# A softmax spread over three engines: GpSimd multiplies by the reciprocal sums, VectorE copies every other unit's transposed probabilities, and a pair's value products are issued in one run

## The chip, the cores and the metric

The kernel runs on one core of a Trainium2 chip. The core has a matrix engine (TensorE, PE in the profile), whose weight loads the profile lists apart as PEld, and three engines for everything else: VectorE (DVE), ScalarE (ACT) and GpSimd (POOL). SyncE (SP) issues most of the transfers from the chip's memory. Each engine works through its own list of instructions in order and waits on semaphores that other engines raise. Matrix products land in PSUM, from which DVE and ACT copy them to SBUF; POOL appears in this kernel only on SBUF operands. The metric is the time of one execution on the device, in microseconds (us): before the change 1459.74, the median of three runs from 1459.05 to 1462.82.

## The reference

Two layers of a diffusion backbone over 640 tokens: 128 prompt tokens and 512 latent tokens. Each layer normalises, projects, runs attention beside a pooling mixer, projects out, and then runs a gated MLP with a width-3 convolution. The change is inside the attention, which is

```python
def block_attention(q, k, v):
    ...
    def one_block(qi):
        s = jnp.einsum('bqkgd,bskd->bkgqs', qi.astype(jnp.float32), kf) * scale
        p = jax.nn.softmax(s, axis=-1)
        return jnp.einsum('bkgqs,bskd->bqkgd', p, vf).astype(q.dtype)
    ob = lax.map(one_block, qb)
```

There are 8 heads of 64 features and 2 key heads. Queries come in blocks of 128. The prompt's block reads 128 keys. Each of the four latent blocks reads 640: 128 cached ones and the 512 latent ones.

## The kernel before

The attention is cut into units of one head and one block of 128 queries: 40 units a layer, 80 in all. They are numbered 0 to 39 in a layer. Of every ten, eight read 640 keys (here called full units) and two neighbours read 128 (short units). The short ones are units 0 and 1, 14 and 15, 24 and 25, 34 and 35. Two neighbours, even and odd, form a pair: the two heads whose outputs share one tile.

A unit i passes through these steps, each on one engine, with the letters that the prediction uses:

- S(i), PE, L1779: the scores, two products for each stretch of keys, into one of two PSUM buffers (`pair0` or `pair1`, by parity). S(i) waits until unit i-2 has left that buffer, which is when its exponential is done.
- the maximum (DVE, L1273) and its negative scaled (DVE, L1279).
- the exponential with a running sum (ACT, L852), into `prob[i % 3]`, one of three SBUF buffers. These are the two halves of `sq` and `v_feat`, so the profile shows those names.
- the reciprocal of the sum (DVE, L1285), and the multiply of the 128x640 probabilities by it (DVE, L1287).
- T(i), PE, L1792: five 128x128 transposes (one for a short unit) into `pair2`. There is one such PSUM buffer, so T(i) waits until unit i-1 has been copied out of it.
- the copy of the transposed probabilities from PSUM to SBUF (ACT, L865), into one of four places, two in `prob_t` and two in `tree`.
- W, PE, L1821: probabilities times values, for the two units of a pair side by side. It is issued in two parts, in two turns of the loop: 12 matmul records (`part` 0) and 8 (`part` 1) for a full pair.

When a group of pairs is done, ACT moves its output (L869) and DVE takes the remainder (L976); the output projection (L1403) waits for those. The order of each engine's list is written out by hand: one loop over i on each engine, with the steps of several units interleaved. On PE turn i issues a part of W, then S(i+2), then T(i-1). On DVE turn i handles the maximum of unit i and the reciprocal of unit i-1. On ACT turn i handles the exponential of unit i and the copy of unit i-2. POOL has no work in the attention loop; its list goes from the rotary products (L587 to L590) to clearing `ssum` (L517).

Of the kernel before, what the change touches and what calls it, by code (L numbers as in the profile page):

```python
# [17 lines left out]
ALU = mybir.AluOpType  # L18
# [3 lines left out]
P = 128  # L22
# [39 lines left out]
def build(nc, x_prompt, x_sample, cache_k, cache_v, c, c_ctx, w_mod, b_mod, norm1_g, w_in,  # L62
# [4 lines left out]
    T = TP + TS  # L67
# [67 lines left out]
    with ExitStack() as ctx:  # L135
# [3 lines left out]
        def sem(name):  # L139
            return ctx.enter_context(nc.semaphore(name))  # L140
# [149 lines left out]
        s_qs_hi, s_qs, s_ks_hi, s_ks = sem("query_hi"), sem("query_split"), sem("key_hi"), sem("keys_split")  # L290
        s_first, s_const0 = [sem(f"first_loaded{i}") for i in range(8)], sem("ident_loaded")
        s_s, s_max, s_neg, s_exp, s_rec, s_prob = sem("scores_done"), sem("max_ready"), sem("neg_max_ready"), sem("exp_done"), sem("reciprocal_ready"), sem("prob_ready")
        s_pt, s_pte, s_o, s_ohi, s_olo = sem("prob_transposed"), sem("prob_t_ready"), sem("head_done"), sem("o_hi"), sem("o_lo")
        s_ctr, s_tap, s_silu = sem("conv_centre"), sem("conv_tap"), sem("silu_ready")
        s_act, s_ahi, s_alo = sem("act_ready"), sem("act_hi_ready"), sem("act_lo_ready")
        s_y, s_yt, s_ye, s_yn = sem("y_gained"), sem("y_transposed"), sem("y_copied"), sem("y_normed")
# [211 lines left out]
        def _(pool):  # L508
# [33 lines left out]
            for L in range(DEPTH):  # L542
# [38 lines left out]
                for e in range(NE):  # L581
# [7 lines left out]
                    pool.wait_ge(s_rp, 2 * E + 2)  # L589
                    pool.tensor_tensor(tgt, tgt, rope[:, 1, :], ALU.add).then_inc(s_qk, 1)  # L590

                clear_sum(2 * L + 1)
                for m in range(NK - 2):
                    add_squares(2 * L + 1, m)
# [23 lines left out]
        def _(act_e):  # L618
# [140 lines left out]
            for L in range(DEPTH):  # L759
# [85 lines left out]
                for i in range(NU + 4):  # L845
                    if i < NU:
                        un = L * NU + i
                        nkeys = P if UNITS[i][0] == 0 else T
                        act_e.wait_ge(s_neg, un + 1)
                        if i >= 3:  # L850
                            act_e.wait_ge(s_pt, un - 2)
                        act_e.activation(prob[i % 3][:, 0:nkeys], lin[i % 2][:, 0:nkeys], ACT.Exp,  # L852
                                         bias=small[:, i % 3, 0:1], scale=rq_of(0, i),
                                         accum_out=small[:, i % 3, 1:2]).then_inc(s_exp, 1)
                        if i in (0, 1):
                            q_hi(3, (i,))
                        if i in (3, 4):
                            q_hi(NQ, (i - 3,))
                    if 2 <= i < NU + 2:
                        j = i - 2  # L860
                        nkeys = P if UNITS[j][0] == 0 else T
                        act_e.wait_ge(s_pt, L * NU + j + 1)
                        if j >= 4:
                            act_e.wait_ge(s_o, L * NU + j - 3)
                        act_e.activation(prob_place[j % 4][:, 0:nkeys], pair[2][:, 0:nkeys], ACT.Copy).then_inc(s_pte, 1)  # L865
                    if i - 4 in GROUP_END:
                        src, dst = o_place(GROUP_END[i - 4])
                        act_e.wait_ge(s_o, L * NU + i - 3)
                        act_e.activation(in_hi[dst], src, ACT.Copy).then_inc(s_ohi, 1)  # L869
# [96 lines left out]
        def _(dve):  # L966
# [211 lines left out]
            for L in range(DEPTH):  # L1178
# [85 lines left out]
                for g in range(NPOOL):  # L1264
                    pool_low(g)
                    if g == 1:
                        q_recip()
                for i in range(NU + 1):
                    if i < NU:
                        un = L * NU + i  # L1270
                        nkeys = P if UNITS[i][0] == 0 else T
                        dve.wait_ge(s_s, un + 1)
                        dve.tensor_reduce(small[:, i % 3, 3:4], lin[i % 2][:, 0:nkeys], AX_X, ALU.max).then_inc(s_max, 1)  # L1273
                        dve.wait_ge(s_max, un + 1)
                        if i >= 3:
                            dve.wait_ge(s_exp, un - 2)
                        if i == 0:
                            dve.wait_ge(s_nrq, L + 1)
                        dve.tensor_tensor(small[:, i % 3, 0:1], small[:, i % 3, 3:4], rq_of(1, i), ALU.mult)\  # L1279
                           .then_inc(s_neg, 1)  # L1280
                    if i > 0:
                        un, j = L * NU + i - 1, (i - 1) % 3
                        nkeys = P if UNITS[i - 1][0] == 0 else T
                        dve.wait_ge(s_exp, un + 1)
                        dve.reciprocal(small[:, j, 2:3], small[:, j, 1:2]).then_inc(s_rec, 1)  # L1285
                        dve.wait_ge(s_rec, un + 1)
                        dve.tensor_scalar(prob[j][:, 0:nkeys], prob[j][:, 0:nkeys],  # L1287
                                          small[:, j, 2:3], None, ALU.mult).then_inc(s_prob, 1)
                    if i in (2, 3):
                        q_low(3, (i - 2,))  # L1290
                    if i in (4, 5):
                        q_low(NQ, (i - 4,))
                    if i - 5 in GROUP_END:
                        o_low(L, GROUP_END[i - 5])
# [102 lines left out]
        def _(pe):  # L1397
# [307 lines left out]
            for L in range(DEPTH):  # L1705
# [77 lines left out]
                def transpose_prob(i):  # L1783
                    un = L * NU + i
                    pe.wait_ge(s_prob, un + 1)
                    if i > 0:
                        pe.wait_ge(s_pte, un)
                    else:
                        pe.wait_ge(s_val, L + 1)
                        pe.wait_ge(s_kout, L + 1)  # L1790
                    for kt in range(1 if UNITS[i][0] == 0 else NT):
                        ins = pe.transpose(pair[2][:, kt * P:(kt + 1) * P], prob[i % 3][:, kt * P:(kt + 1) * P], ident)  # L1792
                    ins.then_inc(s_pt, 1)

                def weigh_pair(i, part):

                    b, h = UNITS[i]
                    pos = i // (NH + 2)  # L1800
                    un = L * NU + i
                    g = h // GRP
                    pe.wait_ge(s_pte, un + 2)
                    if b == 0:

                        if pos > 0:
# [7 lines left out]
                            pe.wait_ge(s_qsd, 2 * (L + 1))  # L1814
                        c = (pos % 2) * 512 + h // 2 * P
                    nkt = 1 if b == 0 else NT
                    for kt in range(min(nkt, 3)) if part == 0 else range(3, nkt):
                        vv = val[:, 0, g * HD:(g + 1) * HD] if b == 0 else \
                            past[:, 1, g * HD:(g + 1) * HD] if kt == 0 else val[:, kt, g * HD:(g + 1) * HD]
                        for side in range(2):  # L1820
                            ins = pe.matmul(pair[3][side * HALF:(side + 1) * HALF, c:c + P], vv,  # L1821
                                            prob_place[(i + side) % 4][:, kt * P:(kt + 1) * P],
                                            start=kt == 0, stop=kt == nkt - 1)
                            if kt == nkt - 1:
                                ins.then_inc(s_o, 1)
# [5 lines left out]
                keep_busy(2, spare)  # L1831
                scores(1)
                keep_busy(4, spare)
                for i in range(NU + 4):
                    if i >= 4:
                        weigh_pair(i - 4 - i % 2, i % 2)
                    if i + 2 < NU:
                        scores(i + 2)
                    if i in (2, 3):
                        keep_busy(2, spare)  # L1840
                    if 1 <= i <= NU:
                        transpose_prob(i - 1)
# [87 lines left out]
```

## Time and profile before

| what | value |
|---|---|
| median of three runs | 1459.74 us (1459.05 to 1462.82) |
| profiled execution, its own time | 1462.87 us |
| its span, first to last instruction | 1459.8 us |
| PE busy | 1423.2 us (97%) |
| DVE busy | 907.5 us (62%) |
| ACT busy | 528.9 us (36%) |
| POOL busy | 392.1 us (27%) |
| attention of layer 0 | 139.9 to 220.3 us of the span |
| attention of layer 1 | 836.0 to 917.4 us of the span |

The shares are averages over stages with different limits. The attention is two stretches of some 80 us, 11% of the span, and what a change in it is worth has to be read there. A timeline row gives start, length, engine, line and operation, output and input with their shape, a count, and in brackets the idle time before it with what ended it. The length of a matmul row includes its way through the array, so the step from one row's start to the next is the time that PE gives to it.

### The profile page before, as it was taken

Reading aid. Unit: us, or ns where it says so; the run is one execution under the profiler, and the core shown is the slowest. Engines: PE = TensorE matmul, PEld = TensorE weight load, DVE = VectorE, ACT = ScalarE, POOL = GpSimd, SP = SyncE. Lnnn points to the kernel's source line nnn. Section 1 sums busy time; section 2 is a strip of 40 time slices with the busy share of each in tenths; the row PEclk is TensorE's granted clock in tenths of the full one; section 3 lists DMA queues with packets and bytes.
Section 4 is the critical chain, followed back from the end, with each engine's and each line's share of the span. In section 5 each row is a group of like instructions: output and inputs, shape, how many; then the busy total and the mean of one; then the engine's idle time right before and its main releaser. Section 6 shows DMA issues by size and latency. Waiting matters only on the chain.

```text
span 1459.8 us, 25284 instructions
## 1 busy us (share of the span) xinstructions
PE 1423.2 (97%) x10031; PEld 1368.6 (94%) x10031; DVE 907.5 (62%) x1438; ACT 528.9 (36%) x791; POOL 392.1 (27%) x265
## 2 busy tenths in 40 slices
PE   7998999999999999999999999999999999999997
PEld 4888779999999999999999977999999999999997
DVE  3646877898876569795875788259844323444333
ACT  3325872442321122323142678234332112332322
POOL 0154001134441015343214700123423101323321
PEclk9999999999999999999999999999999999999999
DMA  9642004344444334345413200133322222222321
GB/s 344 217 172 78 1 2 135 97 130 129 130 144 152 115 96 156 103 130 157 132 55 88 62 2 1 45 102 116 115 72 83 80 69 73 72 72 72 100 60 72
DMA packets 190718, 147.04 MB, mean 101 GB/s; under 512 B 4256, under 2 KB 178984, under 8 KB 188584
## 3 DMA queue, kind: packets, MB, share of 16 engines
q1 hardware_dynamic: 189152, 144.27, 31.4%
q10 hardware_dynamic: 1480, 1.57, 0.3%
q8 instruction: 61, 1.00, 0.3%
q14 instruction: 25, 0.20, 0.0%
HBM read 142.94 MB, written 2.88 MB: 100 GB/s over the span
## 4 chain that ended last, share of the span: by engine, by line
PE 86%; DVE 8%; ACT 2%; issue 2%; DMA 1%; SPq 0%; POOL 0%; DVEq 0%; ACTq 0%
PE pair L1403 67%; PE pair L1419 6%; PE pair L1779 3%; PE pair L1821 3%; PE pair L1792 2%; DVE mod_acc L1009 1%; DVE in_lo L1075 1%; PE pair L1586 1%; DVE norm_t L1065 1%; DVE w_lo L986 1%; DVE conv L1325 1%; DVE small L1273 1%; DMA mod_acc<-in_w_mod_dram 1%; PE pair L1633 1%; DMA xin<-in_x_sample_dram 1%
## 5 line engine op out<-in xcount | busy, mean ns | idle before, releaser
L1403 PE MATMUL pair<-in_hi,w_hi 128*128 128x384 f32 x1728 | 396.1, 310 | 0.2
L1403 PE MATMUL pair<-in_lo,w_hi 128*128 128x384 f32 x1728 | 393.9, 309 | 0.0
L1403 PE MATMUL pair<-in_hi,w_lo 128*128 128x384 f32 x1728 | 393.8, 309 | 0.0
L1325 DVE SCALAR_TENSOR_TENSOR conv<-pair,vec,conv 128x127 f32<-128x127 f32 x352 | 168.7, 541 | 193.4 <-ACT conv L893 193.1
L1403 PEld LDWEIGHTS pair<-in_hi,w_hi 128*128 128x128 f32 x1728 | 264.1, 188 | 5.4 <-issue 3.0
L1403 PEld LDWEIGHTS pair<-in_lo,w_hi 128*128 128x128 f32 x1728 | 264.2, 188 | 0.0
L1403 PEld LDWEIGHTS pair<-in_hi,w_lo 128*128 128x128 f32 x1728 | 264.1, 188 | 0.0
L602 POOL TENSOR_TENSOR silu_a<-silu_a,conv 128x640 f32<-128x640 f32 x44 | 113.0, 2568 | 534.2 <-DVE conv L1325 534.2
L893 ACT ACTIVATE conv<-pair,vec 128x640 f32<-128x640 f32 x88 | 77.8, 886 | 407.6 <-PE pair L1403 405.4
L986 DVE TENSOR_TENSOR w_lo<-w_raw,w_hi 128x1024 fp32r<-128x1024 f32 (+1 forms) x148 | 197.6, 1335 | 41.3 <-ACT w_hi L624 40.8
L624 ACT ACTIVATE w_hi<-w_raw 128x1024 fp32r<-128x1024 f32 (+1 forms) x82 | 96.9, 1182 | 315.8 <-PE pair L1403 286.2
L1009 DVE SCALAR_TENSOR_TENSOR mod_acc<-mod_raw,cond,mod_acc 128x1024 f32<-128x1024 f32 x112 | 180.0, 1652 | 0.0
L1142 DVE SCALAR_TENSOR_TENSOR x<-pair,mod,x 128x128 f32<-128x128 f32 x80 | 40.3, 545 | 169.1 <-PE pair L1403 169.1
L1403 PE MATMUL pair<-act_hi,w_hi 128*128 128x384 f32 x616 | 140.5, 309 | 0.0
L1403 PE MATMUL pair<-act_hi,w_lo 128*128 128x384 f32 x616 | 140.3, 309 | 0.0
L1403 PE MATMUL pair<-act_lo,w_hi 128*128 128x384 f32 x616 | 140.2, 309 | 0.0
L526 POOL TENSOR_TENSOR ssum<-ssum,sq 128x640 f32<-128x640 f32 x24 | 49.1, 2047 | 316.2 <-ACT sq L648 316.2
L1403 PEld LDWEIGHTS pair<-act_lo,w_hi 128*128 128x128 f32 x616 | 94.0, 188 | 0.0
L1403 PEld LDWEIGHTS pair<-act_hi,w_hi 128*128 128x128 f32 x616 | 94.0, 188 | 0.0
L1403 PEld LDWEIGHTS pair<-act_hi,w_lo 128*128 128x128 f32 x616 | 94.0, 188 | 0.0
L606 POOL TENSOR_TENSOR act_lo<-silu_a,act_hi 128x640 f32 x44 | 84.4, 1919 | 7.5 <-POOL act_hi L604 7.5
L639 ACT ACTIVATE w_hi<-w_raw 128x1024 fp32r<-128x1024 f32 x64 | 67.2, 1050 | 0.0
(198 smaller groups left out, 1794.8 us busy)
## 6 DMA issues: line engine op xcount, KB each, us to landing
w_raw<-in_w_up_dram SPq DMA_DIRECT2D x88, 512.0 KB, 3.7
mod_raw<-in_w_mod_dram SPq DMA_DIRECT2D x64, 512.0 KB, 4.3
w_raw<-in_w_down_dram SPq DMA_DIRECT2D x32, 704.0 KB, 4.6
w_raw<-in_w_in_dram SPq DMA_DIRECT2D x20, 512.0 KB, 3.9
w_first<-in_w_mod_dram SPq DMA_DIRECT2D x8, 1024.0 KB, 14.1
w_raw<-in_w_out_dram SPq DMA_DIRECT2D x16, 512.0 KB, 4.2
mod_raw<-in_w_mod_dram SPq DMA_DIRECT2D x4, 1024.0 KB, 6.4
mod_acc<-in_w_mod_dram SPq DMA_DIRECT2D x4, 1024.0 KB, 7.2
```

Source lines behind the costliest of these rows:

```text
L526: pool.tensor_tensor(ssum[:, :], ssum[:, :], sq_slot(m), ALU.add).then_inc(s_ss, 1)
L602: pool.tensor_tensor(silu_a[:, :], silu_a[:, :], conv[:, 1, :], ALU.mult).then_inc(s_act, 1)
L606: pool.tensor_tensor(act_lo[:, j, :], silu_a[:, :], act_hi[:, j, :].bitcast(F32), ALU.subtract).then_inc(s_alo, 1)
L624: act_e.activation(w_hi[:, s, 0:nk, :], w_raw[:, s, 0:nk, :], ACT.Copy).then_inc(s_whi, 1)
L639: act_e.activation(w_hi[:, s, 0:nk, :], w_raw[:, s, 0:nk, :], ACT.Copy).then_inc(s_whi, 1)
L893: act_e.activation(conv[:, s, :], up_result(g, j, s), ACT.Identity, bias=v(L, V_CONVB, s * NF + g * FG + j), scale=v(L, V_TAP[1], s * NF + ...
L986: dve.tensor_tensor(w_lo[:, s, 0:nk, :], w_raw[:, s, 0:nk, :], w_hi[:, s, 0:nk, :].bitcast(F32), ALU.subtract).then_inc(s_wlo, 1)
L1009: dve.scalar_tensor_tensor(out=mod_acc[:, ci, :], in0=mod_raw[:, s, :], scalar=cond[:, ci, ds(k, 1)], in1=mod_acc[:, ci, :], op0=ALU.mult, ...
L1325: ins = dve.scalar_tensor_tensor(out=conv[:, s, d0:d1], in0=up_result(g, j, s)[:, d0 + sh:d1 + sh], scalar=v(L, V_TAP[t], s * NF + g * FG ...
L1403: ins = pe.matmul(dst[:, a:e], w[:, s, k, :], rhs[:, kk, a:e], start=first and r == 0, stop=last and r == 2)
L1419: ins = pe.matmul(dst[:, a:e], w, rhs[:, a:e], start=start, stop=stop)
L1779: ins = pe.matmul(lin[i % 2][:, oc:oc + n], q_st[:, h, b * P:(b + 1) * P], kk[:, h // GRP, kc:kc + n], start=r == 0, stop=r == 1)
```

## The change

Four things change in the attention loop.

1. The multiply by the reciprocal moves from DVE to POOL (new L598), in place, on the same three buffers, for all units.
2. The copies of the transposed probabilities are shared out: ACT keeps those of even units, DVE takes those of odd units. PE's wait for a free transpose buffer alternates between the two semaphores.
3. W of a pair is issued in one run of 20 matmul records in the even turns, instead of 12 and 8 in two turns.
4. In DVE's turn i the copy of unit i-3 stands behind the maximum, the negative and the reciprocal of that turn.

The diff, cut to its core:

```diff
+                for i in range(NU):
+                    un = L * NU + i
+                    nkeys = P if UNITS[i][0] == 0 else T
+                    pool.wait_ge(s_rec, un + 1)
+                    pool.tensor_scalar(prob[i % 3][:, 0:nkeys], prob[i % 3][:, 0:nkeys], small[:, i % 3, 2:3], None,
+                                       ALU.mult).then_inc(s_prob, 1)
...
-                    if 2 <= i < NU + 2:
+                    if 2 <= i < NU + 2 and i % 2 == 0:
                         j = i - 2
                         nkeys = P if UNITS[j][0] == 0 else T
                         act_e.wait_ge(s_pt, L * NU + j + 1)
...
-                for i in range(NU + 1):
+                for i in range(NU + 3):
...
-                    if i > 0:
+                    if 0 < i <= NU:
                         un, j = L * NU + i - 1, (i - 1) % 3
-                        nkeys = P if UNITS[i - 1][0] == 0 else T
                         dve.wait_ge(s_exp, un + 1)
                         dve.reciprocal(small[:, j, 2:3], small[:, j, 1:2]).then_inc(s_rec, 1)
-                        dve.wait_ge(s_rec, un + 1)
-                        dve.tensor_scalar(prob[j][:, 0:nkeys], prob[j][:, 0:nkeys],
-                                          small[:, j, 2:3], None, ALU.mult).then_inc(s_prob, 1)
+                    if i >= 4 and i % 2 == 0:
+
+                        j = i - 3
+                        nkeys = P if UNITS[j][0] == 0 else T
+                        dve.wait_ge(s_pt, L * NU + j + 1)
+                        if j >= 4:
+                            dve.wait_ge(s_o, L * NU + j - 3)
+                        dve.tensor_copy(prob_place[j % 4][:, 0:nkeys], pair[2][:, 0:nkeys]).then_inc(s_ptd, 1)
...
                     pe.wait_ge(s_prob, un + 1)
                     if i > 0:
-                        pe.wait_ge(s_pte, un)
+                        pe.wait_ge(*((s_pte, (un + 1) // 2) if i % 2 == 1 else (s_ptd, un // 2)))
...
-                    pe.wait_ge(s_pte, un + 2)
+                    pe.wait_ge(s_pte, un // 2 + 1)
+                    pe.wait_ge(s_ptd, un // 2 + 1)
...
-                    for kt in range(min(nkt, 3)) if part == 0 else range(3, nkt):
+                    for kt in range(nkt):
...
-                for i in range(NU + 4):
-                    if i >= 4:
-                        weigh_pair(i - 4 - i % 2, i % 2)
+                for i in range(NU + 3):
+                    if i >= 4 and i % 2 == 0:
+                        weigh_pair(i - 4)
```

DVE's list in the steady part of the attention of layer 0, before: two turns, each with the maximum, the negative, the reciprocal and the multiply of `sq` or `v_feat` (L1287).

```order
L1273 TENSOR_REDUCE small<-pair1 128x1 [waits scores_done]
L1279 TENSOR_TENSOR small<-small,rq 128x1 [waits exp_done,max_ready]
L1285 RECIPROCAL small<-small 128x1 [waits exp_done]
L1287 TENSOR_SCALAR v_feat<-v_feat,small 128x640 [waits reciprocal_ready]
L1273 TENSOR_REDUCE small<-pair0 128x1 [waits scores_done]
```

The same place now: an odd turn, an even turn and the start of the next. L1301 is the new copy.

```order
L1282 TENSOR_REDUCE small<-pair1 128x1 [waits scores_done]
L1288 TENSOR_TENSOR small<-small,rq 128x1 [waits exp_done,max_ready]
L1293 RECIPROCAL small<-small 128x1 [waits exp_done]
L1282 TENSOR_REDUCE small<-pair0 128x1 [waits scores_done]
L1288 TENSOR_TENSOR small<-small,rq 128x1 [waits exp_done,max_ready]
L1293 RECIPROCAL small<-small 128x1 [waits exp_done]
L1301 COPY tree<-pair2 128x640 [waits head_done,prob_transposed]
L1282 TENSOR_REDUCE small<-pair1 128x1 [waits scores_done]
```

The multiply is gone from DVE, and in every even turn a copy out of `pair2` stands between that turn's reciprocal and the next maximum.

PE's list at the same place, before: T of one unit, the 8-record part of W (`prob_t` times `val`), S of the unit two further on, T of the next.

```order
L1792 MATMUL pair2<-cst,sq 128x128 [waits prob_t_ready,prob_ready]
L1792 MATMUL pair2<-cst,sq 128x128 x4
L1821 MATMUL pair3<-prob_t,val 64x128 [waits prob_t_ready]
L1821 MATMUL pair3<-prob_t,val 64x128 x3
L1779 MATMUL pair1<-k_hi,q_st 128x384 [waits query_split,exp_done]
L1779 MATMUL pair1<-k_lo,q_st 128x384
L1779 MATMUL pair1<-k_hi,q_st 128x256
L1779 MATMUL pair1<-k_lo,q_st 128x256
L1792 MATMUL pair2<-cst,v_feat 128x128 [waits prob_t_ready,prob_ready]
```

PE's list now, from T of an odd unit to the run of W behind T of the next, even unit (L1805 is T, L1792 is S, L1834 is W, of which the profile counts two records for each product in this list).

```order
L1805 MATMUL pair2<-cst,sq 128x128 [waits prob_t_even_copied,prob_ready]
L1805 MATMUL pair2<-cst,sq 128x128 x4
L1792 MATMUL pair1<-k_hi,q_st 128x384 [waits query_split,exp_done]
L1792 MATMUL pair1<-k_lo,q_st 128x384
L1792 MATMUL pair1<-k_hi,q_st 128x256
L1792 MATMUL pair1<-k_lo,q_st 128x256
L1805 MATMUL pair2<-cst,v_feat 128x128 [waits prob_t_odd_copied,prob_ready]
L1805 MATMUL pair2<-cst,v_feat 128x128 x4
L1834 MATMUL pair3<-tree,past 64x128 [waits prob_t_odd_copied,prob_t_even_copied]
L1834 MATMUL pair3<-tree,past 64x128
L1834 MATMUL pair3<-tree,val 64x128 x8
```

Between T of an odd unit and T of the even unit behind it there is now S alone, where a part of W stood as well. All of W stands behind T of the even unit.

## Rows read from the trace of the kernel before

**Rows 1.** Page, chain that ended last: shares of the span by line.

```profile
PE pair L1403 67%; PE pair L1419 6%; PE pair L1779 3%; PE pair L1821 3%; PE pair L1792 2%; DVE mod_acc L1009 1%; DVE in_lo L1075 1%; PE pair L1586 1%; DVE norm_t L1065 1%; DVE w_lo L986 1%; DVE conv L1325 1%; DVE small L1273 1%; DMA mod_acc<-in_w_mod_dram 1%; PE pair L1633 1%; DMA xin<-in_x_sample_dram 1%
```

**Rows 2.** Windows: us, busy PE, PEld, DVE, ACT, POOL; PE clock, DMA share, GB/s.

```profile
139.90:220.30 80.40, 74.41 (x672) 60.28 (x670) 63.81 (x172) 61.93 (x132) 0.00 (x0) 1.00 0.01 2
836.00:917.40 81.40, 75.42 (x678) 61.24 (x677) 63.80 (x172) 62.28 (x132) 0.20 (x1) 1.00 0.01 2
```

**Rows 3.** Timeline of PE, units 22 to 24: start, length, operation.

```profile
181.35 0.44 PE L1779 MATMUL pair<-k_hi,q_st 128*128 128x384 f32 x1
...
182.68 0.66 PE L1821 MATMUL pair<-prob_t,val 128*64 128x128 f32 x8
183.26 0.45 PE L1779 MATMUL pair<-k_hi,q_st 128*128 128x384 f32 x1
...
183.96 0.71 PE L1792 MATMUL pair<-cst,v_feat 128*128 128x128 f32 x5
184.60 0.44 PE L1821 MATMUL pair<-tree,past 128*64 128x128 f32 x4
...
185.40 0.39 PE L1779 MATMUL pair<-k_hi,q_st 128*128 128x256 f32 x1
```

**Rows 4.** Timeline of PE and DVE, from S of one unit to its negative.

```profile
199.38 0.44 PE L1779 MATMUL pair<-k_hi,q_st 128*128 128x384 f32 x1
...
200.27 0.82 DVE L1273 TENSOR_REDUCE small<-pair 128x1 f32<-128x640 f32 x1 [0.29 <-PE pair L1779]
...
201.13 0.16 DVE L1279 TENSOR_TENSOR small<-small,rq 128x1 f32<-128x1 f32 x1
201.21 0.15 DVE L1285 RECIPROCAL small<-small 128x1 f32<-128x1 f32 x1
```

**Rows 5.** Lines by shape, whole span: xcount, busy us, mean ns of one, idle before.

```profile
L1149 DVE COPY x<-pair 128x640 f32<-128x640 f32 x6 | 4.9, 825 | 16.1 <-PE pair L1662 16.1
L1287 DVE TENSOR_SCALAR sq<-sq,small 128x640 f32<-128x640 f32 x42 | 23.3, 554 | 1.5
L604 POOL CAST act_hi<-silu_a 128x640 f32 x44 | 45.6, 1036 | 7.3 <-POOL silu_a L602 7.3
L526 POOL TENSOR_TENSOR ssum<-ssum,sq 128x640 f32<-128x640 f32 x24 | 49.1, 2047 | 316.2 <-ACT sq L648 316.2
L602 POOL TENSOR_TENSOR silu_a<-silu_a,conv 128x640 f32<-128x640 f32 x44 | 113.0, 2568 | 534.2 <-DVE conv L1325 534.2
```

**Rows 6.** Timeline of PE and ACT at the end of layer 0's attention.

```profile
210.47 0.45 PE L1779 MATMUL pair<-k_hi,q_st 128*128 128x384 f32 x1
...
215.03 0.70 ACT L865 ACTIVATE prob_t<-pair 128x640 f32<-128x640 f32 x1
...
215.87 0.74 PE L1792 MATMUL pair<-cst,v_feat 128*128 128x128 f32 x5 [0.89 <-ACT prob_t L865]
...
219.03 0.44 PE L1821 MATMUL pair<-tree,past 128*64 128x128 f32 x4 [0.21 <-ACT tree L865]
...
220.27 0.45 PE L1403 MATMUL pair<-in_hi,w_hi 128*128 128x384 f32 x1
```

**Rows 7.** Timeline of PE and DVE around short units 24 and 25.

```profile
185.95 0.29 DVE L1273 TENSOR_REDUCE small<-pair 128x1 f32<-128x128 f32 x1
...
188.82 0.44 PE L1779 MATMUL pair<-k_hi,q_st 128*128 128x384 f32 x1
...
192.43 0.44 PE L1779 MATMUL pair<-k_hi,q_st 128*128 128x384 f32 x1
...
195.61 0.44 PE L1779 MATMUL pair<-k_hi,q_st 128*128 128x384 f32 x1
```

**Rows 8.** Timeline of PE after a long wait, and windows as in Rows 2.

```profile
111.79 1.16 PE L1640 MATMUL pair<-mod_acc,ssum 128*32 128x512 f32 x8 [3.35 <-DMA mod_acc<-in_w_mod_dram]
...
113.00:115.00 2.00, 2.00 (x8) 2.00 (x9) 1.97 (x2) 1.93 (x4) 1.92 (x2) 0.50 0.06 18
141.00:150.00 9.00, 6.55 (x45) 5.48 (x45) 7.78 (x22) 6.12 (x15) 0.00 (x0) 1.00 0.00 0
```

More of the change, by code:

```diff
@@ L292, in build @@
         s_s, s_max, s_neg, s_exp, s_rec, s_prob = sem("scores_done"), sem("max_ready"), sem("neg_max_ready"), sem("exp_done"), sem("reciprocal_ready"), sem("prob_ready")
-        s_pt, s_pte, s_o, s_ohi, s_olo = sem("prob_transposed"), sem("prob_t_ready"), sem("head_done"), sem("o_hi"), sem("o_lo")
+        s_pt, s_pte, s_o, s_ohi, s_olo = sem("prob_transposed"), sem("prob_t_even_copied"), sem("head_done"), sem("o_hi"), sem("o_lo")
+        s_ptd = sem("prob_t_odd_copied")
         s_ctr, s_tap, s_silu = sem("conv_centre"), sem("conv_tap"), sem("silu_ready")
@@ L1793, in transpose_prob, with weigh_pair @@
                     ins.then_inc(s_pt, 1)
-                def weigh_pair(i, part):
+                def weigh_pair(i):
                     b, h = UNITS[i]
```

## The prediction

> **What bounds the kernel now.** I read the page's chain of waits first. It runs mostly over PE, and the three attention lines, S, W and T (L1779, L1821, L1792), hold 3%, 3% and 2% of the span [rows 1]: the attention is on the path that ends the kernel, with no slack that a longer attention could use up. Then the windows of the two attention stretches: in 80.40 us PE is busy 74.41, DVE 63.81, ACT 61.93 and POOL not at all [rows 2]. So PE is the bound, and DVE and ACT are each loaded to nearly 80%. POOL is free.
>
> Third, the timeline of PE in the steady part. From S(22) at 181.35 to S(24) at 185.40 two units take 4.05 us, and no row there has idle time in front of it [rows 3]. The steps from row to row are what each piece costs PE: S takes 183.96 - 183.26 = 0.70, T takes 184.60 - 183.96 = 0.64, the 8-record part of W 183.26 - 182.68 = 0.58, the 12-record part 185.40 - 184.60 = 0.80. Their sum, 2 x 0.70 + 2 x 0.64 + 0.58 + 0.80 = 4.06, is the pair's time: PE issues without a gap, and work on other engines is hidden.
>
> **The multiply on DVE goes.** It is 32 instructions of 0.554 us a layer for the full units [rows 5], off an engine that is not the bound. In the steady part this is worth nothing. At the start of a layer it may be: from 141 to 150 us DVE is busy 7.78 of 9.00 and PE 6.55 [rows 8].
>
> **The multiply on POOL.** No row shows POOL doing this operation. Below it lies POOL's one-input pass over the same 128x640, the cast, 1.036 us; above it the two-input passes of 2.047 and 2.568 [rows 5]. I take 1.04, the row nearest in kind (one tensor read, one written). In latency it is covered: after unit i's reciprocal PE issues nearly a whole pair of pieces, over 3 us, before T(i) is due. In throughput a pair may use the pair's time, so up to about 2.3 us each it costs nothing. Behind the multiplies POOL has only the clearing of `ssum`, which is needed after the output projection has begun.
>
> **W in one run.** Twenty records were seen in one run at the end of the layer: from 219.03 to the next product at 220.27, 1.24 us [rows 6], against 0.58 + 0.80 = 1.38 in two parts [rows 3]. This gives PE 0.14 a pair.
>
> **The copy on DVE, and the new wait.** Here the change costs. There is one transpose buffer. T(i) of an even unit i must wait until DVE has copied unit i-1 out of it, and DVE does so in turn i+2, behind the maximum, the negative and the reciprocal of that turn. That maximum is of S(i+2), which PE issues just before T(i-1). What PE has left to do between T(i-1) and T(i) is S(i+3) alone, 0.70. So a closed chain goes through each pair:
>
> - from the start of S(i+2) to the start of its maximum: 200.27 - 199.38 = 0.89 [rows 4]
> - maximum to negative 201.13 - 200.27 = 0.86, negative to reciprocal 0.08 [rows 4]
> - reciprocal to copy: 0.10, between the 0.08 step before it and the reciprocal's own 0.15 [rows 4]
> - the copy: 0.82, DVE's copy of 128x640 from PSUM to SBUF, six of them at 825 ns [rows 5]
> - hand-over to PE: 0.10. After ACT's copies it was 0.14 (215.03 + 0.70 to 215.87) and 0.06 (218.27 + 0.70, the copy that releases the row at 219.03) [rows 6]
> - T(i) 0.64, then the run of W 1.24, then S(i+4) begins.
>
> The sum is 4.73. PE's own work would be 2 x 0.70 + 2 x 0.64 + 1.24 = 3.92, so it stands idle 0.81 in front of each even T. Against 4.05 a steady pair loses 0.68. The other edits do not help: the exponential of unit i+1, which S(i+3) needs, is ready in time, since ACT has a copy less, and ACT's copy of an even unit has S and the whole of W to hide behind.
>
> For the copy the rows leave two ends: 0.825 from PSUM and 0.554 for DVE's pass over the same size from SBUF [rows 5]. The operand here is in PSUM, so I take 0.82. The Trainium skill gives the reason (VectorE: DVE Perf Modes, section "Why PSUM operands drop a tier"): the mode that doubles the rate needs two SBUF read ports and PSUM has one, so 4-byte data from PSUM go at single rate. The rows agree with it; by the faster end each full pair would lose 0.27 less.
>
> **Around the short units** the chain has other terms. Around 24 and 25 the pairs took 3.42 (185.40 to 188.82), 3.61, 3.18 (to 195.61) and 3.77 (to 199.38) [rows 3, 4, 7]. Now:
>
> - S(24) is short: 0.55 to its maximum (185.95), 0.33 through it (its 0.29 and the step to the negative), then 0.08, 0.10, 0.82, 0.10, 0.64, 1.24: 3.86, so +0.44.
> - from S(26): T(24) is one transpose in place of five, before and after: +0.68.
> - from S(28): the copy is that of a short unit, 0.29 like the short maximum, and W has 4 records, 0.36 (0.58 less four of the 0.055 that a record adds): 3.32, so +0.14.
> - from S(30) the full 4.73 against 3.77: +0.96. Then a steady pair, +0.68.
>
> Ten units with their short pair lose 0.44 + 0.68 + 0.14 + 0.96 + 0.68 = 2.90.
>
> **The sum for a layer.** S(8) to S(14) are three steady pairs, +2.04. Units 14 to 33 are two such tens, +5.80. S(34) to S(38) are the first two kinds, +1.12. The tail from S(38) took 220.27 - 210.47 = 9.80 [rows 6]. Now T(36) starts at 2.85 (the chain above up to T), and each later T waits for the copy of the one before: T(37) at 4.4 (ACT), T(38) at 6.1 (DVE), W of 36 and then T(39) at 8.0, DVE's copy to 9.7, the last W to 10.9: +1.1. At the start, units 0 to 7, DVE sheds about five multiplies of 0.55 and takes a short copy (0.29) and a full one (0.82), while the first full chain already holds PE: between -1.6 and +0.7, and I take -0.4. A layer: 2.04 + 5.80 + 1.12 + 1.1 - 0.4 = 9.7. The second layer runs the same lists in 81.4 us [rows 2]: 19.4 for both. The output projection behind each attention waits for its last unit, and its weights are loaded into two buffers in turn, so no load runs further ahead in the longer attention and none of it is given back.
>
> The profiled execution took 1462.87 us, 3.1 above the median of the runs shown. It would come to 1482.3, and the median of 1459.74 to 1479.1.
>
> **Rivals.**
>
> Faster: the new copy ends in time, and PE runs its own 3.92 against 4.05. That needs copy and hand-over within T + S, 1.34 after S(i+2) has been issued. It speaks for it that PE has no gap now and DVE and ACT both lose work. Against it: the maximum in front of the copy alone ends at 0.89 + 0.86 - 0.70 = 1.05 after S, and 1.10 follows. It decides only if maximum and copy together are 0.8 shorter than their rows. Price: 0.13 on some 16 full pairs a layer, 2, and 1.6 at the start, so 7 us less over both, 1453. Chance 5%.
>
> POOL becomes the bound: at 2.57 us each [rows 5] 32 full and 8 short multiplies take 87 us a layer, and with 5 us of lead-in and 4 of tail the attention takes 96 in place of 90: some +16 a layer, 1492. It decides above about 2.4 us. For it: POOL's passes with two inputs took 2.05 and 2.57. Against: this one reads one tensor. The Trainium skill (SBUF — State Buffer, section "Who interferes with whom") says that DVE blocks POOL where a DVE instruction reads two SBUF tensors or runs in a two-port mode; DVE's long ones in the new loop read PSUM. By that rule POOL runs undisturbed here; no row shows this pair of operations. Chance 5%.
>
> PE's clock falls in the new gaps. After the wait of 3.35 us at 111.79 the granted clock was 0.50 of 2.4 GHz from 113 to 115; between 141 and 150 PE was idle 2.45 of 9.00 in gaps and kept 1.00 [rows 8]. The new gaps are 0.8 in 4.7, a smaller share. At the lower level, 1.2 GHz, the 2.6 us of PE's work in each chain would double: +2.6 on 40 pairs, some 100 us more than forecast. Chance 2%.
>
> No change: DVE's copy and PE's gap cost less than worked out and the start gains more. For under 4.4 us this asks for a chain of about 4.2 us. Chance 2%.
>
> **Chances and range.** Forecast 86%. A run of this kernel tells about 0.3%, 4.4 us. Faster 5%, within 0.3% 2%, slower 93% (86 + 5 + 2). The low end takes the copy at 0.55 (0.27 on 15 full chains a layer, 8 us) and the start at its best (2.4): 1468. The high end is POOL as the bound, 1492.
>
> **What would show it.** In the attention windows: 90 us each in place of 80.4 and 81.4, DVE busy less, POOL some 35 us a layer. In PE's timeline: idle time of about 0.8 in front of every T of an even unit, ended by DVE's copy, and none in front of T of odd units; S to S two units on 4.7. POOL's multiply near 1.04, DVE's copy near 0.82. Clock 1.00. The prediction is wrong if even T's follow S without a gap, if PE's waits name POOL, or if the loss lies outside the two attention stretches.

## The result, and the profile after

The changed kernel takes 1482.07 us, the median of four runs (1480.56 to 1486.93), against 1459.52 for the kernel before on the same chip: a ratio of 1.0154 [1.0134, 1.0175], 22.5 us more. Forecast was 1479.1, slower, in a range of 1468 to 1492. The profiled execution took 1480.56 (span 1478.6), that of before 1462.87. One run of e4 below fell in a slower state (1744.04 us at a granted clock of 0.75) and stands in no ratio.

The page's chain of waits, shares of the span by line, after:

```profile
PE pair L1416 66%; PE pair L1432 6%; PE pair L1834 3%; DVE small L1282 2%; PE pair L1792 2%; PE pair L1805 2%; DVE mod_acc L1018 1%; DVE in_lo L1084 1%; PE pair L1599 1%; DVE norm_t L1074 1%; DMA rows<-in_final_norm_g_dram 1%; POOL sq L598 1%; DVE w_lo L995 1%; DVE tree L1301 1%; DVE prob_t L1301 1%
```

Beside [rows 1] DVE's maximum (L1282) has risen from 1% to 2%, and its new copy (L1301) and POOL's multiply (L598) have entered: the path through the attention no longer stays on PE.

The attention runs from the first S to the first product of the output projection: 136.07 to 226.98 in layer 0, 90.91 us, and 843.78 to 936.27 in layer 1, 92.49. Before it was 139.94 to 220.27 and 837.05 to 917.37, 80.33 and 80.32 (the 836.0 of the table ahead is 1 us early). That is 10.6 and 12.2 more, 22.8 in all, which covers the 22.5 of the medians. The two profiled spans lie only 18.8 apart because the stretch ahead of layer 0's attention was 3.9 shorter in the one of after; the changed loop has no part in it, and over the twelve profiled runs of this study the attention of layer 0 begins anywhere between 135.8 and 139.9.

Windows of the two attention stretches, after: us, busy PE, PEld, DVE, ACT, POOL (with instructions), PE clock, DMA share, GB/s.

```profile
136.07:226.98 90.91, 72.20 (x671) 60.44 (x669) 55.70 (x152) 51.53 (x112) 66.90 (x41) 1.00 0.01 2
843.78:936.27 92.49, 73.77 (x671) 61.77 (x669) 55.77 (x152) 51.51 (x112) 66.91 (x41) 0.98 0.01 1
```

In layer 0 PE was busy 74 of 80 us [rows 2] and is now busy 72 of 91; DVE (63.8 before, 55.7 now) and ACT (61.9, 51.5) have become lighter as well. No engine is full: a stretch that gets longer while all three loaded engines get lighter is waiting on a chain, or on POOL. POOL's 67 us is nearly twice the 35 that I had forecast; e1 tests whether it is the one waited for.

One steady pair, timeline of PE, DVE and POOL, after (ACT and PEld rows are left out):

```profile
155.95 0.45 PE L1792 MATMUL pair<-k_hi,q_st 128*128 128x384 f32 x1
...
156.65 0.71 PE L1805 MATMUL pair<-cst,sq 128*128 128x128 f32 x5
156.85 0.82 DVE L1282 TENSOR_REDUCE small<-pair 128x1 f32<-128x640 f32 x1 [1.96 <-PE pair L1792]
157.11 0.42 PE L1792 MATMUL pair<-k_hi,q_st 128*128 128x384 f32 x1
...
157.78 0.16 DVE L1293 RECIPROCAL small<-small 128x1 f32<-128x1 f32 x1
157.85 0.81 DVE L1301 COPY tree<-pair 128x640 f32<-128x640 f32 x1
...
158.03 3.75 POOL L598 TENSOR_SCALAR sq<-sq,small 128x640 f32<-128x640 f32 x2 [1.02 <-DVE small L1293]
...
158.81 0.74 PE L1805 MATMUL pair<-cst,v_feat 128*128 128x128 f32 x5 [0.87 <-DVE tree L1301]
...
159.47 0.44 PE L1834 MATMUL pair<-tree,past 128*64 128x128 f32 x4
...
160.72 0.45 PE L1792 MATMUL pair<-k_hi,q_st 128*128 128x384 f32 x1
```

The pair takes 160.72 - 155.95 = 4.77 where [rows 3] had 4.05. T of the odd unit (156.65) has nothing in front of it; T of the even unit (158.81) waits, and the row names DVE's copy. (Its 0.87 counts from the end of S's last row, which includes the way through the array; counted from the end of S's step of 0.70 the gap is 1.00.) The chain of waits over this pair (start, us, what; "issue" is time that no row explains, and its shortest pieces are left out) shows the same loop without a break:

```profile
156.02 0.80 PE pair L1792 x4
...
156.85 0.83 DVE small L1282
...
157.70 0.04 DVE small L1288
...
157.78 0.16 DVE small L1293
157.94 0.73 DVE tree L1301
158.67 0.14 issue
158.81 0.74 PE pair L1805 x5
159.54 1.24 PE pair L1834 x20
```

From S to maximum, through negative and reciprocal to the copy, to T and W, and round again: the steps that the prediction summed. In its order they took 0.90, 0.85, 0.08, 0.07, 0.81, 0.15, 0.66 and 1.25, together 4.77 for 4.73.

### The profile page after: what moved, and what is told of

The parts are those of the page before. It is cut to its first block, busy times and chain, and to the rows that moved or that the text cites. A ratio compares the mean times of both kernels' runs of the same rounds, so it can differ in the third digit from the quotient of the medians.

```text
span 1478.6 us, 25296 instructions
## 1 busy us (share of the span) xinstructions
PE 1418.3 (96%) x10031; PEld 1368.6 (93%) x10031; DVE 891.5 (60%) x1398; ACT 508.2 (34%) x751; POOL 524.9 (36%) x345
## 4 chain that ended last, share of the span: by engine, by line
PE 82%; DVE 11%; ACT 2%; POOL 2%; DMA 2%; issue 1%; ACTq 0%; SPq 0%; DVEq 0%
PE pair L1416 66%; PE pair L1432 6%; PE pair L1834 3%; DVE small L1282 2%; PE pair L1792 2%; PE pair L1805 2%; DVE mod_acc L1018 1%; DVE in_lo L1084 1%; PE pair L1599 1%; DVE norm_t L1074 1%; DMA rows<-in_final_norm_g_dram 1%; POOL sq L598 1%; DVE w_lo L995 1%; DVE tree L1301 1%; DVE prob_t L1301 1%
## 5 line engine op out<-in xcount | busy, mean ns | idle before, releaser
L598 POOL TENSOR_SCALAR sq<-sq,small 128x640 f32<-128x640 f32 (+1 forms) x54 | 88.1, 1636 | 34.4 <-DVE small L1293 34.0
L1282 DVE TENSOR_REDUCE small<-pair 128x1 f32<-128x640 f32 (+1 forms) x80 | 57.0, 713 | 55.0 <-PE pair L1792 54.9
```

Of the source, the lines that this page charges most:

```text
L598: pool.tensor_scalar(prob[i % 3][:, 0:nkeys], prob[i % 3][:, 0:nkeys], small[:, i % 3, 2:3], None, ALU.mult).then_inc(s_prob, 1)
```

## The experiments

Attention is the sum of both layers, read from the traces as above; a pair is one steady pair near 155 to 165 us. Differences are of medians, against the kernel before in the same job. The medians of e2, e3, e4 and e9 lie up to 0.6 us outside what was expected; e5 and e6 miss by more, as told there.

| kernel | pair, us | attention, us | ratio to before |
|---|---|---|---|
| before | 4.05 | 160.65 | 1 |
| after | 4.77 | 183.40 | 1.0154 [1.0134, 1.0175] |
| e1 POOL multiplies half | 4.76 | 183.44 | 1.014 [1.0119, 1.0161] |
| e2 a second copy on DVE | 5.16 | 195.48 | 1.0239 [1.0201, 1.0277] |
| e3 W in two parts again | 4.33 | 169.46 | 1.007 [1.0046, 1.0093] |
| e4 ACT copies all again | 4.20 | 173.09 | 1.0075 [1.0049, 1.0101] |
| e5 only the multiply moved | 4.05 | 163.36 | 1.0039 [1.0025, 1.0052] |
| e6 W in odd turns | 4.20 | 173.06 | 1.0069 [1.0052, 1.0086] |
| e7 copy ahead of the maximum | 4.66 | 186.38 | 1.0188 [1.0171, 1.0205] |
| e8 multiply back on DVE | 5.37 | 206.78 | 1.0324 [1.0307, 1.0341] |
| e9 before, T ahead of S | 4.13 | 169.49 | 1.0055 [1.0039, 1.0071] |
| e10 e9, ACT copies first | 4.01 | 160.67 | 0.9996 [0.9986, 1.0005] |

**e1: is it POOL's pace?** After, with POOL multiplying only the first 320 columns.

```diff
-pool.tensor_scalar(prob[i % 3][:, 0:nkeys], prob[i % 3][:, 0:nkeys], ...
+pool.tensor_scalar(prob[i % 3][:, 0:min(nkeys, T // 2)], prob[i % 3][:, 0:min(nkeys, T // 2)], ...
```

> The changed kernel with one edit: POOL multiplies only the first 320 of a full unit's 640 probabilities (the rest stays undivided). Theory A, the closed chain: the loss comes from the even T's that wait for DVE's copy of the odd unit, which stands behind the maximum of the newest scores; POOL's 1.89 us is hidden but for the last units of a layer. Then this run takes what the changed kernel took, 1482, or up to 4 us less from the two tails; pairs stay at 4.77. Theory B, POOL sets the pace: its multiply took 1.89 us where 1.04 was forecast, it is busy 66 of 89 us, and weight loads of T name it as releaser. Then half the columns, about 1.1 us a multiply, give back most of the loss: 1467 or less.

Timeline, the same place in e1:

```profile
158.30 0.80 DVE L1301 COPY tree<-pair 128x640 f32<-128x640 f32 x1
158.47 1.08 POOL L598 TENSOR_SCALAR sq<-sq,small 128x320 f32<-128x320 f32 x1 [1.97 <-DVE small L1293]
...
159.25 0.74 PE L1805 MATMUL pair<-cst,v_feat 128*128 128x128 f32 x5 [0.87 <-DVE tree L1301]
```

The multiply shrank from 1.89 to 1.08, and the wait in front of T is 0.87 as before, on the same copy. POOL's pace does not set the loop of the changed kernel.

**e2: does DVE's work ahead of T's release count in full?** After, with one more copy, of the first half into an unused buffer.

```diff
+dve.tensor_copy(k_rstd[:, 0:nkeys // 2], pair[2][:, 0:nkeys // 2])
 dve.tensor_copy(prob_place[j % 4][:, 0:nkeys], pair[2][:, 0:nkeys]).then_inc(s_ptd, 1)
```

> The changed kernel with one edit: ahead of each DVE copy of an odd unit DVE copies the first half of the same columns once more, into a tile that nothing reads (about 0.45 us for 320 columns). Theory A: the copy is a term of the chain, so each full pair grows from 4.77 to about 5.2, on some 16 pairs a layer: +14, 1494 to 1498. Theory B: DVE is busy 60 percent and POOL sets the pace: within 3 us of 1482.

Timeline of e2, the new copy, the old one and T:

```profile
158.58 0.47 DVE L1301 COPY k_rstd<-pair 128x320 f32<-128x320 f32 x1
158.97 0.81 DVE L1302 COPY tree<-pair 128x640 f32<-128x640 f32 x1
...
159.93 0.74 PE L1806 MATMUL pair<-cst,v_feat 128*128 128x128 f32 x5 [1.26 <-DVE tree L1302]
```

The old copy starts 0.46 behind the reciprocal (158.51) instead of 0.07; that is 0.39 later, T waits 0.39 longer (1.26 for 0.87), and the pair is 0.39 longer. In the attention of layer 0 DVE is busy 62.55 of 97.58 us, so it has time to spare; what it does ahead of the copy is nevertheless paid one for one.

**e3: the cover that W gave.** After, with W of a pair in 12 and 8 records in two turns, as before the change.

```diff
-                    if i >= 4 and i % 2 == 0:
-                        weigh_pair(i - 4)
+                    if i >= 4:
+                        weigh_pair(i - 4 - i % 2, i % 2)
```

> The changed kernel with one edit undone: W of a pair again in two parts of 12 and 8 records in two turns, so that 0.58 us of PE's work stands between T of an odd unit and T of the even one behind it. Theory A: the even T is still due 2.87 after S, but PE then has 0.70 + 0.64 + 0.58 + 0.70 = 2.62 to do; the gap falls from 0.8 to 0.25, a pair takes about 4.3, and the kernel 1470 to 1474. Theory B: POOL's pace is the same, 1482 within 3 us.

Timeline of PE in e3:

```profile
156.39 0.44 PE L1792 MATMUL pair<-k_hi,q_st 128*128 128x384 f32 x1
...
157.09 0.71 PE L1805 MATMUL pair<-cst,sq 128*128 128x128 f32 x5
...
157.73 0.66 PE L1834 MATMUL pair<-prob_t,val 128*64 128x128 f32 x8
...
158.32 0.44 PE L1792 MATMUL pair<-k_hi,q_st 128*128 128x384 f32 x1
...
159.25 0.74 PE L1805 MATMUL pair<-cst,v_feat 128*128 128x128 f32 x5
```

From S to T of the even unit there are 159.25 - 156.39 = 2.86, to a hundredth the 158.81 - 155.95 of after. The chain is untouched (DVE's copy starts at 158.30 and takes 0.80). But PE now has the 8-record part of W to issue in it, and of the gap 0.23 is left: 2.86 - 0.70 (S) - 0.64 (T) - 0.59 (W) - 0.70 (S).

**e4: the copies back on ACT, W still in one run.**

```diff
-                    if 2 <= i < NU + 2 and i % 2 == 0:
+                    if 2 <= i < NU + 2:
```
(with DVE's copy and its semaphore taken out)

> The changed kernel with one edit undone: ACT copies the transposed probabilities of all units again; POOL multiplies and W stays in one run. Theory A: the even T waits for ACT's copy alone, 0.74 + 0.70 + 0.14 = 1.58 after the odd T, where PE has 1.34 to do; the gap is about 0.24, a pair takes about 4.2, and the kernel 1466 to 1472, still above 1459.5 because W in one run leaves S alone between two T's. Theory B: 1482 within 3 us, or slower as ACT takes more.

Timeline of e4, both T of a pair:

```profile
155.62 0.71 PE L1797 MATMUL pair<-cst,sq 128*128 128x128 f32 x5
...
156.36 0.70 ACT L874 ACTIVATE tree<-pair 128x640 f32<-128x640 f32 x1 [1.01 <-PE pair L1797]
...
157.21 0.74 PE L1797 MATMUL pair<-cst,v_feat 128*128 128x128 f32 x5 [0.30 <-ACT tree L874]
```

ACT's copy starts right behind T, with nothing ahead of it, and still S alone does not cover it: T to T is 1.59. So W in one run costs by itself. On top of e5 it adds 0.15 to a pair and 9.7 us to the attention; DVE's copies alone (e3 less e5) add 0.28 and 6.1; both together (after less e5) 0.72 and 20.0. In the pair that is 0.29 more than the two one by one. In the attention it is 4.2 more, of which 1.6 is a fall of PE's clock in the tail of layer 1 that after has and these three have not (see the clock below). The copy and the run of W draw on the same cover.

**e5: the multiply alone.** Before, with only the multiply on POOL.

```diff
+                    pool.tensor_scalar(prob[i % 3][:, 0:nkeys], prob[i % 3][:, 0:nkeys], small[:, i % 3, 2:3], None, ALU.mult).then_inc(s_prob, 1)
...
-                        dve.tensor_scalar(prob[j][:, 0:nkeys], ..., ALU.mult).then_inc(s_prob, 1)
```

> The kernel before with the multiply on GpSimd as its only change: ScalarE copies all units, the pair's values stay in two parts. Theory A (the loss is the chain through VectorE's copy and the single S that covers it): no chain, pairs of 4.05 to 4.10 us as before, within +0 to +4 us of the kernel before (the multiply of 1.89 in place of 0.55 shows only in the tails). Rival D (the multiply on GpSimd carries a good part of the loss): half of the 22 us or more, +10 and up, pairs of 4.4 or longer, with PE's waits naming POOL.

The steady pair is 4.05, PE without a gap. The 1.4 us a layer are 1.0 more in the tail and 0.6 more in each of the two tens, less 0.8 at the start of the layer, where the prediction had looked for a gain. Timeline of PE in e5, a T behind short units and one of the tail, both waiting for POOL:

```profile
176.33 0.77 PE L1797 MATMUL pair<-cst,sq 128*128 128x128 f32 x5 [0.28 <-POOL sq L598]
...
211.74 0.76 PE L1797 MATMUL pair<-cst,sq 128*128 128x128 f32 x5 [0.73 <-POOL sq L598]
```

The median is 5.1 above before (interval 3.7 to 7.6), the attention accounts for 2.7. The rest stays open: behind layer 0's attention the other stretches of the two profiled runs are equal to within 0.6, and ahead of it e5 was the shorter by 3.3. It is above the 0 to 4 that I expected, and far from half of the loss.

**e6: W moved to the other side.** After, with the run of W in odd turns, between T of the odd and T of the even unit.

```diff
-                    if i >= 4 and i % 2 == 0:
-                        weigh_pair(i - 4)
+                    if i >= 5 and i % 2 == 1:
+                        weigh_pair(i - 5)
```

> The changed kernel with the run of W moved to the odd turns, so that W stands between T of an odd unit and T of the even unit behind it; VectorE still copies the odd units. Theory A: VectorE's copy now has S and W to hide behind (about 2.0 us after T), so its gap goes; ScalarE's copy of the even unit is left with S alone, 0.70, against the copy's 0.70 and two hand-overs, a gap of some 0.3: pairs of 4.1 to 4.3 us, +2 to +10 us against the kernel before. Rival C (VectorE's copy costs as such, by VectorE's load or by what it delays behind itself, wherever W stands): pairs stay near 4.7, +20 or more.

Timeline of e6, the T that waits for ACT's copy, and DVE's copy behind it:

```profile
157.01 0.74 PE L1805 MATMUL pair<-cst,sq 128*128 128x128 f32 x5 [0.30 <-ACT tree L874]
...
157.84 0.82 DVE L1301 COPY tree<-pair 128x640 f32<-128x640 f32 x1
```

DVE's copy, the one that T waited for, now runs beside W (157.67 to 158.91), and no T of e6 waits for it. The pair is that of e4 to the hundredth, with the wait of e4 (0.30, on ACT's copy). The 11.3 us are above the 2 to 10 expected; in layer 1 the attention took 87.82 against 85.24 in layer 0, with the granted clock at 0.50 to 0.53 from 922 to 928. Outside the steady pairs POOL has taken the copy's place: 28 T's of the two layers wait over 0.1 us for its multiply, 13.9 us together (16 and 9.1 in e4, 11 and 4.0 in e5). So e1 clears POOL only where DVE's copy is waited for anyway.

**e7: the copy ahead of the maximum.** After, with DVE's copy at the head of its even turn.

```diff
+                    if i >= 4 and i % 2 == 0:
+                        ... dve.tensor_copy(prob_place[j % 4][:, 0:nkeys], pair[2][:, 0:nkeys]).then_inc(s_ptd, 1)
                         dve.tensor_reduce(small[:, i % 3, 3:4], lin[i % 2][:, 0:nkeys], AX_X, ALU.max).then_inc(s_max, 1)
```

> The changed kernel with VectorE's copy of unit i-3 moved to the head of its even turn, ahead of the maximum. Theory A: the copy's wait for T of the odd unit now stands ahead of the maximum of S two units on; the copy starts right behind T, but the maximum, the exponential and with them the S that waits for the exponential come later by the copy's 0.8 and more; the loop is closed again and the time is about that of the changed kernel, pairs of 4.5 to 5.0, +16 to +28 us against the kernel before. Rival E (only the place behind maximum, negative and reciprocal costs; a copy right behind T is as good as ScalarE's): pairs near 4.1 to 4.2, under +8 us.

Timeline of e7:

```profile
157.42 1.89 POOL L598 TENSOR_SCALAR sq<-sq,small 128x640 f32<-128x640 f32 x1 [0.91 <-DVE small L1301]
...
160.16 0.82 DVE L1285 COPY tree<-pair 128x640 f32<-128x640 f32 x1 [1.70 <-PE pair L1805]
...
160.90 0.81 DVE L1290 TENSOR_REDUCE small<-pair 128x1 f32<-128x640 f32 x1
...
162.08 1.89 POOL L598 TENSOR_SCALAR sq<-sq,small 128x640 f32<-128x640 f32 x1 [0.91 <-DVE small L1301]
```

The size is what I expected, but the chain is another: multiply, T (159.36), copy, maximum, reciprocal, next multiply, 162.08 - 157.42 = 4.66. Here POOL's 1.89 is on the path. DVE stands idle 1.70 ahead of the copy, waiting for T, and the maximum stands behind it.

**e8: the multiply back on DVE, ahead of the copy.**

```diff
                         dve.reciprocal(small[:, j, 2:3], small[:, j, 1:2]).then_inc(s_rec, 1)
+                        dve.tensor_scalar(prob[j][:, 0:nkeys], prob[j][:, 0:nkeys], small[:, j, 2:3], None, ALU.mult).then_inc(s_prob, 1)
```

> The changed kernel with the multiply back on VectorE, behind the reciprocal and ahead of the copy; GpSimd has nothing in the loop. Theory A (every instruction of VectorE ahead of its copy lies on the closed chain): one multiply of 0.55 and its hand-over of 0.1 more on each pair's chain, pairs of 5.3 to 5.5, +40 to +50 us against the kernel before. Rival C (the copy costs through VectorE's share of busy time): VectorE has 0.8 to 0.9 of idle time a pair for two multiplies of 0.55, pairs of 4.8 to 5.0, +22 to +30.

Timeline of DVE and PE, e8:

```profile
159.91 0.55 DVE L1289 TENSOR_SCALAR sq<-sq,small 128x640 f32<-128x640 f32 x1
160.38 0.82 DVE L1298 COPY prob_t<-pair 128x640 f32<-128x640 f32 x1
...
161.34 0.74 PE L1802 MATMUL pair<-cst,sq 128*128 128x128 f32 x5 [1.47 <-DVE prob_t L1298]
```

Reciprocal to copy is 0.66 here (159.72 to 160.38) and 0.07 in after; the pair grows by 0.60, and 47.8 us are lost. Beside the other edits, moving the multiply off DVE saves 23 us of attention: the edit that costs 2.7 us on the kernel before (e5) is needed by the edit beside it.

**e9 and e10: an order that beats both?** In the steady pair of after, T followed by S takes 157.11 - 156.65 = 0.46, against 0.64 where W follows. So I put T ahead of S in the kernel before (e9), and in e10 ACT's copy ahead of its exponential as well.

```diff
+                    if 1 <= i <= NU:
+                        transpose_prob(i - 1)
                     if i + 2 < NU:
                         scores(i + 2)
-                    if 1 <= i <= NU:
-                        transpose_prob(i - 1)
```

> The kernel before with one change: in each turn PE issues W's part, then T(i-1), then S(i+2), so that T stands behind W and ahead of S. In the traces so far T takes 0.46 where S follows it at once, and 0.64 where W does, so PE's own work may fall from 4.06 to about 3.7 a pair. Theory F (the same chain accounting as in the changed kernel): ScalarE's copy of T(i-2) now meets the exponential of S(i), which is ahead of it in ScalarE's list, and the next T waits for that copy; from S(i) 1.8 to the exponential, 1.1 through it, 0.7 the copy, 0.15 hand-over, 0.46 T, to S(i+2): about 4.2 a pair, +3 to +8 us. Rival G (PE's work alone decides): 3.7 a pair, -8 to -14 us.

> As the run with T ahead of S, and ScalarE copies unit i-2 ahead of the exponential of unit i. Theory F: the loop is now T's 0.74 to its copy, the copy 0.7, the exponential 0.9 and 0.1 to the S that waits for it, less the 0.46 of T that is counted in S's step: 1.98 a unit, 3.95 to 4.0 a pair against 4.05, -4 to 0 us against the kernel before. Rival G: 3.7 a pair, -8 to -14 us. If T's shorter step is paid back by W behind S, 4.05 a pair and no change.

e9 is slower, 4.13 a pair, near the 4.2 expected of the chain through ACT; e10 is no different from before, 4.01 a pair. In e10 S followed by W takes 0.78 instead of 0.70, and T 0.53: what T wins by its neighbour S pays back in part, and the rest is too little to be measured. Nothing here beats the kernel before.

## Why the prediction was right, and where it was off

The direction, the place and the mechanism are those forecast: a closed chain from S through DVE's copy to T of the even unit. e3 and e6 take the gap away by giving PE work to do in it, e2 and e8 lengthen it by what is put ahead of the copy, e1 shows that POOL is not it. One of the prediction's own signs of being wrong came all the same, if only at the ends of a layer: five T's of layer 0, three at its start (0.37, 0.11 and 0.54) and two in its tail (0.60 and 1.10), wait for POOL. With POOL's multiply halved (e1) other waits take their place, and the attention is no shorter.

| term of layer 0 | forecast | measured |
|---|---|---|
| units 0 to 7 | -0.4 | -0.1 |
| S(8) to S(14) | +2.04 | +2.1 |
| two tens | +5.80 | +6.3 |
| S(34) to S(38) | +1.12 | +1.3 |
| tail | +1.1 | +1.0 |
| sum | +9.7 | +10.6 |

Five steps missed.

- **POOL's multiply.** I took 1.04; it takes 1.89, inside the bounds of 1.04 to 2.57 [rows 5]. Line by shape, after (count, busy us, mean ns, idle before):

```profile
L598 POOL TENSOR_SCALAR sq<-sq,small 128x640 f32<-128x640 f32 x42 | 79.6, 1901 | 13.3 <-DVE small L1293 12.9
```

  It stayed hidden in the steady pair, but with little to spare behind short units: the multiply that T at 201.17 needs ended at 200.78, against 201.03 for the copy that it waited for. "Up to 2.3" was too generous there. DVE's copy came as forecast, 0.81 in the steady pair above; that a copy out of PSUM does not reach the 0.554 of the pass over SBUF [rows 5] agrees with the rule cited (the Trainium skill, VectorE: DVE Perf Modes, "Why PSUM operands drop a tier").

- **PE's own work in the pair.** I put 3.92 and a gap of 0.81; the rows give 0.70 + 0.46 + 0.70 + 0.66 + 1.25 = 3.77 and a gap of 1.00. T's step of 0.64 was read from rows where W follows it. The pair did not depend on it, since the chain sets it: 4.77 for 4.73.

- **The tens.** 3.1 each for 2.90: each of the five pairs came out 0.03 to 0.11 longer than its sum.

- **The tail.** Its sum is right by two errors. T(36) waits only for the copy of a short unit and starts at 2.31 after S(38), not 2.85; then T(37) and T(38) wait for POOL, which I had not put there. Timeline of PE, layer 0, after:

```profile
218.46 0.74 PE L1805 MATMUL pair<-cst,sq 128*128 128x128 f32 x5 [0.76 <-DVE tree L1301]
...
220.17 0.77 PE L1805 MATMUL pair<-cst,sq 128*128 128x128 f32 x5 [0.60 <-POOL sq L598]
222.03 0.77 PE L1805 MATMUL pair<-cst,v_feat 128*128 128x128 f32 x5 [1.10 <-POOL v_feat L598]
...
225.74 0.44 PE L1834 MATMUL pair<-tree,past 128*64 128x128 f32 x4 [1.01 <-DVE tree L1301]
```

  In [rows 6] the waits at this place were 0.89 and less, on ACT. The price of POOL's length is small: with the halved multiply (e1) these two T's wait 0.52 for ACT's copy and 1.07 for DVE's, and T(36) to the last W takes 7.11 for 7.28.

- **The clock.** I gave its fall 2%, as a threat to the whole loop. The loop kept 1.00, but in layer 1 the tail took 12.43, 1.6 more than in layer 0. Windows of after, layer 0 and then layer 1, columns as above:

```profile
220.00:222.00 2.00, 0.77 (x5) 0.53 (x5) 1.15 (x3) 0.98 (x3) 2.00 (x3) 1.00 0.00 0
222.00:224.00 2.00, 1.97 (x26) 1.64 (x26) 0.00 (x0) 0.70 (x1) 2.00 (x2) 1.00 0.00 0
...
930.00:932.00 2.00, 2.00 (x21) 1.83 (x21) 0.00 (x0) 0.70 (x1) 2.00 (x2) 0.60 0.00 0
932.00:934.00 2.00, 2.00 (x13) 1.36 (x9) 0.00 (x0) 0.00 (x0) 0.11 (x1) 0.54 0.03 8
```

  After the same two waits on POOL (0.60 and 1.10 in layer 0, 0.59 and 1.10 in layer 1) PE ran W and T at 2.4 GHz in layer 0, and in layer 1 at a granted 0.60 and 0.54 of it, which is mostly the level of 1.2. In e7 it was layer 0's tail that fell (0.50 from 228 to 230). What decides between two equal gaps these rows do not show; it stays open. Of the 3.4 us by which the attention exceeds the forecast of 19.4, 1.6 are this and 1.8 the terms above.

## What to carry to other kernels

When two engines share one buffer, write down the loop that runs through it (producer, what stands ahead of the copy in the copier's list, copy, next producer) and compare it with the work that the producer has between its two uses; the busy shares do not show it. Two edits that each look free may use up the same cover: here the copy on DVE and W in one run cost 0.72 us a pair together and 0.43 one by one, and the multiply's move costs 2.7 us of attention or saves 23 according to what stands beside it. A step read from the trace belongs to its neighbours: T cost 0.46 or 0.64 by what was issued next.

## What the runs showed of the hardware

POOL's multiply by a per-row scalar takes 0.60 us for 128 columns, 1.08 for 320 and 1.89 for 640: (1.89 - 0.60) / 512 = 2.5 ns a column. That is far from DVE's 0.55 for the same pass, and nearly twice POOL's cast (1.036) [rows 5]. The Trainium skill (GPSIMD Engine Reference, section 3.1, "Elementwise — side-by-side cycle accounting") names about 1.8 cycles an element at 1.2 GHz as the best case and 2.6 for two inputs; 2.5 ns would be 3.0 of them, an estimate, above both, and the measurement decides.

At the start of a layer the multiply is up to 0.62 longer when DVE subtracts two SBUF tensors (L1222) beside it. DVE's and POOL's rows of after:

```profile
138.67 0.61 POOL L598 TENSOR_SCALAR sq<-sq,small 128x128 f32<-128x128 f32 x1 [4.80 <-DVE small L1293]
...
140.59 0.82 DVE L1222 TENSOR_TENSOR q_st<-qk,q_st 64x640 fp32r<-64x640 f32 x1
140.66 1.23 POOL L598 TENSOR_SCALAR sq<-sq,small 128x128 f32<-128x128 f32 x1 [1.37 <-DVE small L1293]
...
142.63 2.51 POOL L598 TENSOR_SCALAR v_feat<-v_feat,small 128x640 f32<-128x640 f32 x1 [0.74 <-DVE small L1293]
```

The same 128x128 pass takes 0.61 alone and 1.23 where it starts 0.07 behind L1222, the 128x640 pass 1.89 and 2.51; the next two multiplies, which start 0.52 and 0.58 behind an L1222, take 2.06 and 2.00. Beside the maxima and copies that read PSUM the pass stays at 1.89. The prediction had POOL undisturbed, looking at those alone, and overlooked the four L1222 in the first turns of each layer. The rule which it cited (the Trainium skill, SBUF — State Buffer, "Who interferes with whom") is that DVE with two SBUF inputs contends with POOL's reads. The trace agrees: 0.62 us for 128x128 and for 128x640 alike.
